# Compressed attention blocks from whole token rows: key and value of a head turned together, and a first layer in 64-row products

## The chip, the core and the metric

The kernel runs on one core of a Trainium2 chip as one program. The metric is the device time of one launch in microseconds (us). Matrix products and transposes run on TensorE (PE, its weight loads PEld), copies and element-wise work on VectorE (DVE) and ScalarE (ACT). Transfers are issued by SyncE (SP) and GpSimd (POOL) and carried by 16 DMA engines.

## What is computed

The kernel is one inference step of a hybrid decoder layer for a prompt of 256 tokens and a sample group of 8 sequences with 8 new tokens each: RMSNorm, one combined projection, sparse attention, a state space mixer, a gated MLP, an output projection and a mixture of experts. The change touches one piece of the sparse attention, the compression of the key and value rows:

```
def compress(rows, pos, w1, w2):
    n_cmp = (L - CMP_BLOCK) // CMP_STRIDE + 1            # blocks of 32 tokens, every 16
    idx = arange(n_cmp)[:, None] * CMP_STRIDE + arange(CMP_BLOCK)[None, :]
    blocks = rows[:, idx] + pos[:, None, :]
    flat = swapaxes(blocks, 2, 3).reshape(Bn, n_cmp, N_KV_HEADS, CMP_BLOCK * HEAD_DIM)
    return gelu(flat @ w1) @ w2
```

It is done for keys and for values (with weights of their own), for 4 heads of 64 values. A sample sequence has 2048 cached tokens in 16 pages of 128 tokens; a page in memory is (token, head, key or value, 64 values), so a token is one row of 512 floats (2 KB). `page_table` says which pages belong to a sequence.

## The kernel before

The program is a chain of phases, each a block that all engines enter and leave together. The ones that matter here, in order of time:

- `phase_norm_in` normalises the tokens and turns them. SP issues the loads of the tokens, of the constants, then of nine small feature tables into `feat_rows` (line 234; `cmp_pos` is the last), then the first four pieces of `w_in`. TensorE's first instruction (line 281) turns `feat_rows` and waits for all nine.
- `phase_project` streams `w_in` in 14 chunks of four pieces. ACT and DVE split each piece into a high and a low part, TensorE multiplies. SP issues first the replication of a bias table in memory (`bias_rep`, line 407, 3 MB read and written), then the pieces of `w_in` for the second chunk and on, in the same queue. POOL issues the odd pages of sequence 0 at the start of this phase, SP the even ones at its end, then `compress_weights`.
- `phase_compress` handles nine sequences one after the other: eight samples of 16 pages (8 tiles of 128 token pairs each) and then the prompt (1 tile). Two page buffers alternate; the load of sequence b waits until sequence b-2 has been turned.
- `phase_prompt_attention` follows. Its scores (line 874) are products with 64 rows that alternate between the two row halves of TensorE, each half writing a PSUM bank of its own.

How a page is loaded (lines 443 to 451): a page is split into even and odd tokens, one transfer for each. Partition p holds token pair p; in it, for each head and each of key and value, the 64 values of the even token stand beside the 64 of the odd one. So a transfer of 128 KB consists of 512 pieces of 256 bytes.

How a sequence is compressed on TensorE (lines 553 to 615), `kv` 0 for keys and 1 for values:

- `turn(q, 0)`: 8 groups of 4 transposes, each 128 pairs x (even and odd token's 64 key values); a group fills one of four PSUM banks, and DVE and ACT copy the groups in turn into `cmp_xT` (line 627). A group waits until the one four before it has been copied.
- `half_blocks(s, q, 0)`: 8 products of 128 rows (the 64 values of an even and of an odd token) with 128 columns of `w1` (first and second half of a 32-token block) and 512 moving columns (4 heads x 128 strides). In fp32 each is two instructions, so 16 records. They write bank 0 of `cmp_zps`.
- `second_layer(s-1)`, in three sequences the transposes of query and key heads, `turn(q, 1)`, `key_sums(s-1)`, `half_blocks(s, q, 1)` for values into bank 1.

After each half-block ACT moves the half that belongs to the next stride to other partitions (`move_half`, line 722) and DVE adds the two halves (`add_halves`, line 647): for keys in the middle of the sequence, for values at its end. In DVE's program the additions of a sequence's end stand ahead of the copies of the next sequence's first groups; in sequences 2 to 4 the work on the query heads (`head_pairs`) stands ahead of them.

Before sequence 0 TensorE computes the bias of the positions (line 599): 32 products of 128 rows with one moving column, 16 for keys and 16 for values; their sum must be copied by DVE before the first transpose.

## Time and profile before

| | |
|---|---|
| median of 3 runs | 1847.01 us (1842.51 to 1847.62) |
| profiled execution, span | 1848.2 us |
| TensorE busy | 1548.8 us, 84% |
| VectorE busy | 1154.3 us, 62% |
| ScalarE busy | 831.7 us, 45% |
| GpSimd busy | 255.0 us, 14% |
| DMA packets | 325268, of which under 512 bytes 193829 |
| mean granted TensorE clock | 0.896 |

The times are read as a sum of phases in order: a microsecond matters only where the engine that ends its phase last spends it. Busy times of pipelined matrix products overlap, so the time of a row of them is read from start to start. In the rows below, "idle before" names what the engine waited for just before the row, and the granted clock is 1.00 at 2.4 GHz and 0.50 at 1.2 GHz.

### The profile page before, as it was taken

The page shows a single profiled execution, that of the slowest core. Times are in us where ns is not written, and L with a number is a line of the kernel's source. Part 1 is how long each engine was busy: PE and PEld are TensorE (multiplying, and loading weights), DVE is VectorE, ACT ScalarE, POOL GpSimd, SP SyncE. Part 2 cuts the span into 40 slices and gives each one's busy share as a digit, 9 for nine tenths or more (in the row PEclk, how much of TensorE's full clock was granted, in tenths as well). Part 3 has the DMA queues.
Part 4 walks back from the last instruction along what each step waited for, and adds up shares of the span by engine and source line. Part 5 has one row for each costly group of instructions (what it writes and reads, how often), then busy time and mean ns, then how long its engine had stood idle before and what let it go on. Part 6 is the DMA issues. An engine that isn't in the chain of part 4 may idle for free. (4 is left out here: it accounts for less than half of the span.)

```text
span 1848.2 us, 28212 instructions
## 1 busy us (share of the span) xinstructions
PE 1548.8 (84%) x9312; PEld 1224.3 (66%) x9312; DVE 1154.3 (62%) x1673; ACT 831.7 (45%) x1079; POOL 255.0 (14%) x350
## 2 busy tenths in 40 slices
PE   3899999989968988877414599759999999999997
PEld 2799998555547765554302477547887787788786
DVE  4243342564323656656797734467899789889788
ACT  4132231343424634433202423435776677677575
POOL 0100002443110025654420000010000000000000
PEclk9999999999965769989657699869999999999999
DMA  5844458999633548996100563149999999999996
GB/s 161 227 145 132 144 143 147 176 160 150 91 80 62 212 85 187 212 206 166 22 0 4 160 228 127 66 153 324 354 358 319 336 367 325 346 376 331 324 366 251
DMA packets 325268, 370.73 MB, mean 201 GB/s; under 512 B 193829, under 2 KB 227906, under 8 KB 314834
## 3 DMA queue, kind: packets, MB, share of 16 engines
q1 hardware_dynamic: 309506, 326.66, 58.4%
q0 software_dynamic: 14544, 43.01, 10.3%
q8 instruction: 31, 0.51, 0.1%
q10 hardware_dynamic: 1152, 0.26, 0.1%
q14 instruction: 35, 0.29, 0.1%
HBM read 361.79 MB, written 19.47 MB: 206 GB/s over the span
## 5 line engine op out<-in xcount | busy, mean ns | idle before, releaser
L154 DVE TENSOR_TENSOR w_low<-w_raw,w_high 128x2048 fp32r<-128x2048 f32 x212 | 484.7, 2290 | 115.6 <-ACT w_high L150 115.0
L150 ACT CAST w_high<-w_raw 128x2048 fp32r<-128x2048 f32 x212 | 405.3, 1916 | 196.0 <-PE ex_A L161 98.0
L159 PE MATMUL ex_A<-w_high,ex_XT_high 128*128 128x512 f32 x512 | 204.5, 399 | 0.0
L160 PE MATMUL ex_A<-w_low,ex_XT_high 128*128 128x512 f32 x512 | 203.0, 397 | 0.0
L161 PE MATMUL ex_A<-w_high,ex_XT 128*128 128x512 f32 x512 | 202.8, 396 | 0.0
L159 PE MATMUL proj_acc<-w_in_high,hT_high 128*128 128x296 f32 x448 | 135.2, 302 | 14.0 <-DVE w_in_low L154 14.0
L450 POOL DMA_DIRECT2D cmp_pages<-in_cache_kv_cmp x128 | 87.6, 688 | 384.1 <-issue 384.1
L160 PE MATMUL proj_acc<-w_in_low,hT_high 128*128 128x296 f32 x448 | 135.1, 302 | 0.0
L161 PE MATMUL proj_acc<-w_in_high,hT_low 128*128 128x296 f32 x448 | 134.8, 301 | 0.0
L573 PE MATMUL cmp_zps<-cmp_xT,cmp_w1s 128*128 128x512 f32 (+1 forms) x288 | 119.4, 570 | 10.3 <-DVE cmp_xT L627 6.7
L154 DVE TENSOR_TENSOR w_in_low<-w_in_slot,w_in_high 128x1184 fp32r<-128x1184 f32 x56 | 76.5, 1390 | 80.2 <-ACT w_in_high L150 80.2
L159 PEld LDWEIGHTS ex_A<-w_high,ex_XT_high 128*128 128x128 f32 x512 | 97.3, 190 | 22.8
L161 PEld LDWEIGHTS ex_A<-w_high,ex_XT 128*128 128x128 f32 x512 | 97.1, 190 | 22.8
L160 PEld LDWEIGHTS ex_A<-w_low,ex_XT_high 128*128 128x128 f32 x512 | 97.1, 190 | 22.2
L159 PE MATMUL ex_Y<-w_high,ex_hT_high 128*128 128x512 f32 x256 | 105.9, 414 | 0.0
L150 ACT CAST w_in_high<-w_in_slot 128x1184 fp32r<-128x1184 f32 x56 | 64.9, 1185 | 85.7 <-PE proj_acc L341 58.5
L160 PE MATMUL ex_Y<-w_low,ex_hT_high 128*128 128x512 f32 x256 | 102.9, 402 | 0.0
L161 PE MATMUL ex_Y<-w_high,ex_hT 128*128 128x512 f32 x256 | 102.8, 402 | 0.0
L573 PEld LDWEIGHTS cmp_zps<-cmp_xT,cmp_w1s 128*128 128x128 f32 x288 | 52.9, 198 | 68.8 <-issue 53.8
L159 PEld LDWEIGHTS proj_acc<-w_in_high,hT_high 128*128 128x128 f32 x448 | 85.4, 191 | 14.5 <-DVE w_in_low L154 14.4
L160 PEld LDWEIGHTS proj_acc<-w_in_low,hT_high 128*128 128x128 f32 x448 | 85.5, 191 | 0.0
L161 PEld LDWEIGHTS proj_acc<-w_in_high,hT_low 128*128 128x128 f32 x448 | 85.4, 191 | 0.0
(526 smaller groups left out, 2819.4 us busy)
## 6 DMA issues: line engine op xcount, KB each, us to landing
w_raw<-in_expert_w SPq DMA_DIRECT2D x196, 1024.0 KB, 5.3
w_in_slot<-in_w_in SPq DMA_DIRECT2D x56, 592.0 KB, 4.9
cmp_pages<-in_cache_kv_cmp POOLq DMA_DIRECT2D x128, 128.0 KB, 7.7
cmp_pages<-in_cache_kv_cmp SPq DMA_DIRECT2D x128, 128.0 KB, 6.6
w_raw<-in_w_out SPq DMA_DIRECT2D x16, 1024.0 KB, 7.0
sel_k_rows<-in_cache_kv_sel POOLq DMA_DIRECT2D x64, 128.0 KB
sel_k_rows<-in_cache_kv_sel SPq DMA_DIRECT2D x64, 128.0 KB, 3.7
sel_v_rows<-in_cache_kv_sel SPq DMA_DIRECT2D x64, 128.0 KB, 3.6
```

The costliest lines, as they stand in the source:

```text
L150: return copy(high.bitcast(F32R), x)
L154: return dve.tensor_tensor(low.bitcast(F32R), x, high, ALU.subtract)
L159: pe.matmul(out, r(a_high), r(b_high), start=start, stop=False)
L160: pe.matmul(out, r(a_high), r(b_low), start=False, stop=False)
L161: return pe.matmul(out, r(a_low), r(b_high), start=False, stop=stop)
L450: eng.dma_start(view(m.cmp_pages[u][(j % 2) * 64:(j % 2) * 64 + 64, j // 2, r2 * HD:], (P, 8), (1, HD)), page[r2]).then_inc(m.cmp_pages_in ...
L573: mm = pe.matmul(view(zps[:, kv, :], (q.hb, NKV), (16, q.tiles), (1, 16)), m.w1[:, kv, rp, :], mov, start=(rp == 0), stop=(rp == 7))
```

## The change

A page comes as one transfer: partition p gets the two whole rows of token pair p, 4 KB in one piece (even token's 512 floats, then the odd one's). The prompt's rows come as one transfer too. In a page buffer, key and value of a head now stand side by side for one token, so a transpose gives 64 rows of keys over 64 rows of values for one token parity `r2`. The first layer therefore contracts 64 rows at a time: keys on the upper row half, values on the lower, alternating, and a sequence's half-blocks are split by token parity, not by key and value; both PSUM banks gather over the whole sequence and are complete at its end. `w1` keeps its size with another arrangement, the position bias becomes 2 x 32 products of 64 rows, and `cmp_pos` is loaded in two transfers of 64 columns (so ten feature transfers in all). The move and the addition of the first half go from the middle of a sequence to its end, and `values` on ACT follows `gelus` directly. TensorE waits for the additions of the sequence before only ahead of the first half-block of a sequence.

```
-                src = io[name]
-                sp.dma_start(frow[o:o + rows, :], dram(src, 0, (P, rows), (1, P))).then_inc(feat_in, 16)
+                if name == "cmp_pos":
+                    continue
+                sp.dma_start(frow[o:o + rows, :], dram(io[name], 0, (P, rows), (1, P))).then_inc(feat_in, 16)
+            o, rows = FEAT_AT["cmp_pos"]
+            for kv in range(2):
+                sp.dma_start(frow[o:o + rows, kv * HD:kv * HD + HD], dram(io["cmp_pos"], kv * rows * HD, (HD, rows), (1, HD))).then_inc(feat_in, 16)
...
-        page = io["cache_kv_cmp"][bass.ds(r, 1)].rearrange("n l (p q) h k d -> q p (n l h k) d", q=2)
-        for r2 in range(2):
-            eng.dma_start(view(m.cmp_pages[u][(j % 2) * 64:(j % 2) * 64 + 64, j // 2, r2 * HD:], (P, 8), (1, HD)),
-                          page[r2]).then_inc(m.cmp_pages_in[odd][u], 16)
+        page = io["cache_kv_cmp"][bass.ds(r, 1)].rearrange("n l (p q) h k d -> p (n l q h k d)", q=2)
+        eng.dma_start(m.cmp_pages[u][(j % 2) * 64:(j % 2) * 64 + 64, j // 2, :], page).then_inc(m.cmp_pages_in[odd][u], 16)
...
-            for r2 in range(2):
-                sp.dma_start(view(m.cmp_pages[0][:, 0, r2 * HD:], (P, 8), (1, HD)),
-                             dram(io["p_kv_cmp"], r2 * 512, (1024, P), (HD, 8), (1, HD))).then_inc(m.p_pages_in, 16)
+            sp.dma_start(m.cmp_pages[0][:, 0, :], dram(io["p_kv_cmp"], 0, (1024, P), (1, 1024))).then_inc(m.p_pages_in, 16)
...
-            def turn(q, kv):
+            def turn(q, r2):
...
-                        pair = q.pages[:, j, (h * 2 + kv) * P:(h * 2 + kv + 1) * P]
-                        mm = pe.transpose(out[:, c * P:(c + 1) * P], pair, m.const("by_pair"))
+                        key_value = q.pages[:, j, r2 * kv_flat + h * P:r2 * kv_flat + (h + 1) * P]
+                        mm = pe.transpose(out[:, c * P:(c + 1) * P], key_value, m.const("by_pair"))
...
-                if s:
-                    pe.wait_ge(summed, 2 * s - 1 + kv)
+                if s and r2 == 0:
+                    pe.wait_ge(summed, 2 * s)
                 for rp in range(8):
-                    mov = view(xT[:, rp * 16:], (q.tiles * P, NKV), (P, q.tiles), (1, 16))
-                    mm = pe.matmul(view(zps[:, kv, :], (q.hb, NKV), (16, q.tiles), (1, 16)), m.w1[:, kv, rp, :], mov,
-                                   start=(rp == 0), stop=(rp == 7))
-                mm.then_inc(halves, 1)
+                    for kv in range(2):
+                        mov = view(xT[rows[kv], rp * 16:], (q.tiles * P, NKV), (P, q.tiles), (1, 16))
+                        mm = pe.matmul(view(zps[:, kv, :], (q.hb, NKV), (16, q.tiles), (1, 16)), m.w1[rows[kv], 2 * rp + r2, :], mov,
+                                       start=(rp == 0 and r2 == 0), stop=(rp == 7 and r2 == 1))
+                        if rp == 7 and r2:
+                            mm.then_inc(halves, 1)
...
-                for n in range(16):
-                    col = FEAT_AT["cmp_pos"][0] + kv * 16 + n
-                    half = (n // 8) ^ kv
-                    mm = pe.matmul(kps[kv * HD:kv * HD + HD, 0:1], m.w1[:, kv, n % 8, half * HD:half * HD + HD],
-                                   m.feat[:, col:col + 1], start=(n == 0), stop=(n == 15))
+                for n in range(32):
+                    col = FEAT_AT["cmp_pos"][0] + n
+                    half = (n // 16) ^ kv
+                    mm = pe.matmul(kps[kv * HD:kv * HD + HD, 0:1], m.w1[rows[kv], n % 16, half * HD:half * HD + HD],
+                                   m.feat[rows[kv], col:col + 1], start=(n == 0), stop=(n == 31))
...
-                add_halves(s, q, 0)
                 if s:
                     keys(s - 1, seqs[s - 1])
...
                     head_pairs(HEADS_IN.index(s + 1))
+                add_halves(s, q, 0)
                 add_halves(s, q, 1)
...
                     gelus(s - 1, seqs[s - 1])
-                move_half(s, q, 0)
-                if s:
                     values(s - 1, seqs[s - 1])
...
+                move_half(s, q, 0)
                 move_half(s, q, 1)
```

## Rows read from the trace of the kernel before

**Rows 1.** First part of the page: busy time, share of the span, instructions.
```profile
PE 1548.8 (84%) x9312; PEld 1224.3 (66%) x9312; DVE 1154.3 (62%) x1673; ACT 831.7 (45%) x1079; POOL 255.0 (14%) x350
```

**Rows 2.** Windows, compression: stretch, length; busy by engine; clock, DMA share, GB/s.
```profile
325.00:350.00 25.00, 23.60 (x110) 14.37 (x111) 11.11 (x15) 8.31 (x14) 10.92 (x16) 1.00 1.19 176
```

**Rows 3.** Waits of TensorE in 300 to 530 us: total us, times, longest.
```profile
PE cmp_zps L573 <- DVE cmp_xT L627: 6.7, 8, 1.7
PE cmp_tps L553 <- DVE cmp_xT L627: 6.2, 8, 1.5
```

**Rows 4.** Timeline, end of sequence 0: start, duration, engine, line, operation, what, count, idle before.
```profile
331.96 1.91 PE L553 MATMUL cmp_tps<-cpack,cmp_pages 128*128 128x128 f32 x16
...
332.16 0.58 ACT L722 COPY cmp_late_half<-cmp_zps 64x512 f32<-64x512 f32 x1 [7.29 <-PE cmp_zps L573]
...
332.77 0.69 DVE L647 TENSOR_TENSOR cmp_pre<-cmp_zps,cmp_late_half 64x508 f32<-64x508 f32 x1 [8.23 <-ACT cmp_late_half L722]
...
333.50 1.29 DVE L627 COPY cmp_xT<-cmp_tps 128x512 f32<-128x512 f32 x2
...
334.25 1.97 PE L553 MATMUL cmp_tps<-cpack,cmp_pages 128*128 128x128 f32 x16 [0.37 <-DVE cmp_xT L627]
...
336.93 0.67 PE L573 MATMUL cmp_zps<-cmp_xT,cmp_w1s 128*128 128x512 f32 x1 [0.72 <-DVE cmp_xT L627]
```

**Rows 5.** Timeline of DVE, then of TensorE: end of sequence 3, with head work.
```profile
411.52 0.69 DVE L647 TENSOR_TENSOR cmp_pre<-cmp_zps,cmp_late_half 64x508 f32<-64x508 f32 x1
...
412.99 1.97 PE L553 MATMUL cmp_tps<-cpack,cmp_pages 128*128 128x128 f32 x16 [1.47 <-DVE cmp_xT L627]
```

**Rows 6.** Windows of line 573 alone (one half-block): PE, PEld, clock, DMA share, GB/s.
```profile
361.90:368.60 6.70, 6.62 (x16) 2.96 (x16) 1.00 1.18 178
```

**Rows 7.** Windows of line 874 alone (64-row scores), then timeline of TensorE.
```profile
630.40:633.60 3.20, 3.19 (x16) 2.55 (x16) 0.50 0.48 202
...
603.70:604.20 0.50, 0.48 (x4) 0.46 (x6) 1.00 0.00 0
...
563.34 0.37 PE L885 MATMUL pa_X<-kc_p,qkT 64*128 64x15 f32 x1
563.51 0.42 PE L874 MATMUL pa_S<-qkT 64*128 64x128 f32 x1
```

**Rows 8.** Position bias: timeline of TensorE; windows of line 599; windows of all.
```profile
301.78 4.84 PE L599 MATMUL cmp_kps<-feat,cmp_w1s 128*64 128x1 f32 x64 [1.57 <-PEq L396]
...
303.90:306.50 2.60, 2.60 (x27) 2.60 (x25) 0.50 0.82 192
...
306.80:310.70 3.90, 3.83 (x18) 3.83 (x19) 1.40 (x3) 0.71 (x2) 3.18 (x5) 0.50 1.17 186
```

**Rows 9.** Waits of TensorE in 0 to 302 us; timeline of SP: last feature transfer.
```profile
PE norm_tps L281 <- DMA feat_rows<-in_cmp_pos: 16.8, 1, 16.8
PE proj_acc L159 <- DVE w_in_low L154: 14.0, 2, 9.1
...
7.23 0.32 SPq L234 DMA_DIRECT2D feat_rows<-in_cmp_pos  x1
```

**Rows 10.** Windows before the second chunk of w_in; timeline of ACT there.
```profile
51.00:63.00 12.00, 12.00 (x90) 11.87 (x88) 0.00 (x0) 0.00 (x0) 3.82 (x6) 1.00 1.05 242
...
66.00:72.00 6.00, 0.00 (x0) 0.00 (x0) 1.25 (x1) 1.95 (x2) 0.00 (x0) 0.70 1.07 340
...
69.54 1.18 ACT L150 CAST w_in_high<-w_in_slot 128x1184 fp32r<-128x1184 f32 x1 [24.33 <-DMA w_in_slot<-in_w_in]
```

**Rows 11.** The prompt's half-blocks: timeline of TensorE, first; windows, second.
```profile
517.25 2.18 PE L573 MATMUL cmp_zps<-cmp_xT,cmp_w1s 128*128 128x64 f32 x16 [1.68 <-DVE cmp_xT L627]
...
524.30:527.50 3.20, 3.20 (x17) 3.20 (x16) 1.65 (x1) 1.51 (x2) 0.00 (x0) 0.50 0.00 0
```

**Rows 12.** Timeline of TensorE: from a 128-row half-block to a 64-row product.
```profile
393.73 1.45 PE L573 MATMUL cmp_zps<-cmp_xT,cmp_w1s 128*128 128x512 f32 x3
395.11 1.09 PE L584 MATMUL cmp_vps<-cmp_w2s,cmp_gelu 64*127 64x64 f32 x8
```

More of the change, by code:

```diff
@@ L279, in _ @@
             pe.wait_ge(const_in, 16)
-            pe.wait_ge(feat_in, 16 * len(FEAT))
+            pe.wait_ge(feat_in, 16 * (len(FEAT) + 1))
             pe.transpose(tps[:, 0, :NFEAT], frow[:], C("ident")[:NFEAT, :NFEAT]).then_inc(feat_turned, 1)
@@ L458, in compress_weights @@
             col = (half ^ kv) * HD
-            sp.dma_start(m.w1[:, kv, :, col:col + HD],
-                         dram(io["cmp_w1"], (kv * 2048 + half * 1024) * HD, (HD, P), (P * HD, 8), (1, HD))).then_inc(m.cmp_w_in, 16)
+            sp.dma_start(m.w1[kv * HD:kv * HD + HD, :, col:col + HD],
+                         dram(io["cmp_w1"], (kv * 2048 + half * 1024) * HD, (HD, HD), (HD * HD, 16), (1, HD))).then_inc(m.cmp_w_in, 16)
     sp.dma_start(m.w2[:], dram(io["cmp_w2"], 0, (HD, P), (1, HD))).then_inc(m.cmp_w_in, 16)
@@ L545, in bank @@
                 return tps[:, n % 4, :]
-            def turn(q, kv):
+            def turn(q, r2):
                 for g in range(q.tiles):
-                    out = bank(q.first[kv] + g)
+                    out = bank(q.first[r2] + g)
                     for c in range(4):
                         h, j = divmod(4 * g + c, q.tiles)
-                        pair = q.pages[:, j, (h * 2 + kv) * P:(h * 2 + kv + 1) * P]
-                        mm = pe.transpose(out[:, c * P:(c + 1) * P], pair, m.const("by_pair"))
+                        key_value = q.pages[:, j, r2 * kv_flat + h * P:r2 * kv_flat + (h + 1) * P]
+                        mm = pe.transpose(out[:, c * P:(c + 1) * P], key_value, m.const("by_pair"))
                     mm.then_inc(turned, 1)
@@ L563, in turn_heads, with half_blocks @@
                     mm.then_inc(turned, 1)
-            def half_blocks(s, q, kv):
-                done = q.first[kv] + q.tiles
+            def half_blocks(s, q, r2):
+                done = q.first[r2] + q.tiles
                 pe.wait_ge(stored_v, (done + 1) // 2)
                 pe.wait_ge(stored_a, done // 2)
-                if s:
-                    pe.wait_ge(summed, 2 * s - 1 + kv)
+                if s and r2 == 0:
+                    pe.wait_ge(summed, 2 * s)
                 for rp in range(8):
-                    mov = view(xT[:, rp * 16:], (q.tiles * P, NKV), (P, q.tiles), (1, 16))
-                    mm = pe.matmul(view(zps[:, kv, :], (q.hb, NKV), (16, q.tiles), (1, 16)), m.w1[:, kv, rp, :], mov,
-                                   start=(rp == 0), stop=(rp == 7))
-                mm.then_inc(halves, 1)
+                    for kv in range(2):
[4 more added lines that the diff above has]
+                            mm.then_inc(halves, 1)
             def second_layer(s, q):
@@ L604, in _ @@
                 if s == PROMPT:
-                    pe.wait_ge(m.p_pages_in, 32)
+                    pe.wait_ge(m.p_pages_in, 16)
                 else:
                     for odd in range(2):
-                        pe.wait_ge(m.cmp_pages_in[odd][s % 2], (s // 2 + 1) * (16 * NPG))
+                        pe.wait_ge(m.cmp_pages_in[odd][s % 2], (s // 2 + 1) * (8 * NPG))
                 turn(q, 0)
@@ L2712, in decoder_step @@
             sbr = lambda n, sh: pages.enter_context(nc.sbuf_tensor(n, sh, F32, side="right"))
-            m.w1, m.w2 = sbr("cmp_w1s", [P, 2, 8, P]), sbr("cmp_w2s", [P, HD])
+            m.w1, m.w2 = sbr("cmp_w1s", [P, 16, P]), sbr("cmp_w2s", [P, HD])
             m.cmp_pages = [sbr("cmp_pages0", [P, 8, 2 * NKV * 2 * HD])]
```

## The prediction

> **What bounds the kernel now.** The first part of the page comes first [rows 1]: TensorE is busy 84% of the span, no other engine near it. But that is a mean over phases, so the stretch of the change is opened next. In the compression (302 to 530 us) the windows show TensorE busy in 23.6 of 25 us, at full clock, while the DMA engines are full too (share 1.19), at only 176 GB/s [rows 2]. Two resources are near their limit, and the waits say which one sets the pace: TensorE's longest waits are for DVE's copies into `cmp_xT`, 6.7 and 6.2 us in all, and no wait for a page is among them [rows 3]. So in this phase the 256-byte transfers are slow but hidden, and saving them buys nothing there. TensorE and, at a sequence's seams, DVE are what counts.
>
> The timeline of a seam shows how [rows 4]. TensorE starts the next sequence's transposes at 331.96, ACT moves the last half at 332.16, DVE adds it at 332.77, and only at 333.50 can DVE copy the first transposed group. TensorE has four banks, waits 0.37 us for the fifth, and reaches the half-block at 336.93 after 0.72 us more. DVE's chain from the addition on is unbroken, so what is put ahead of it moves the half-block by as much.
>
> Then I looked at where the pages meet other transfers. TensorE's largest wait outside the start is 14.0 us for split pieces of `w_in`, 9.1 of it at once [rows 9]; ACT waited 24.33 us for that piece to land, until 69.54 [rows 10]. The piece is queued behind the bias replication, and the same DMA engines carry POOL's eight odd pages of sequence 0.
>
> **The change, part by part.** I sum against the profiled span, 1848.2 us, and carry the sum to the median, 1847.0, which lies 1.2 us below.
>
> *Early pages.* Eight pages of 262,144 bytes are 2.1 MB in pieces of 256 bytes. From 51 to 63 us the engines were full (share 1.05) and moved 242 GB/s x 12 us = 2.9 MB; from 66 to 72 us, with rows of 1.2 KB, they moved 340 GB/s at the same share [rows 10]. At that rate the 2.9 MB take 8.5 us, 3.5 less, and `w_in` lands so much earlier. The wait is 9.1 us, so all of it would be TensorE's. Other end: 0, if the replication, which reads and writes memory, is the limit itself; below that, a loss of 1 us if larger pieces hold the engines longer between its packets. I take -3.0, nearest to the row of 66 us, since whole rows go to SBUF there too. The Trainium skill, DMA: Bandwidth & Descriptors, Specifications, puts line rate at 512 bytes and more and HBM at some 358 GB/s for a core. By that estimate the pages take 5.9 us and the other 0.8 MB 2.4, so 3.7 us would be saved and the sum below be 0.7 lower; no run here shows that limit.
>
> *One feature transfer more.* TensorE's first instruction waits 16.8 us, for the last of these transfers [rows 9]. One more small transfer: +0.3, from 0 to 0.6, about what SP takes to issue one (0.32) [rows 9].
>
> *Position bias.* 64 records of 64 columns and one moving column take 4.84 us, with nothing beside them on TensorE; they become 128 [rows 8]. Each costs as much with 64 rows: its time is the load and the start, not the rows. At half clock, where the second part of them ran, 27 took 2.6 us, about 0.1 each; in the first part, at full clock, 37 took 2.1, under 0.06. So 64 more cost 3.7 to 6.8 us. Most will fall behind the clock's drop: +6.3. The transposes behind them start at half clock, which here lasted 3.9 us more [rows 8] and cost about half of that; with a longer stretch of light work ahead of it I add 0.6 (0 to 1.9).
>
> *First layer.* A half-block is 16 records of 0.43 us from start to start, 6.62 us busy [rows 6]. It becomes 32 records of 64 rows with the same 512 moving columns. The price hangs on whether the two row halves run side by side. The trace shows this very pattern in the prompt's scores: 16 records of 64x256, alternating halves and banks, in 3.2 us at 1.2 GHz [rows 7]. One after the other, 256 fp32 columns in one record (half of the 0.43 us of 512, and twice that at half clock) need 0.43 us, 6.8 us for 16. So two run at once. In the same group, records of line 885 on one half and of line 874 on the other start between one another. At full clock four such records fit in 0.5 us [rows 7]. So first-layer time stays: 0, from 0 to +1.3 (0.08 for a first load per half-block). Weight loads are hidden: one takes under 0.2 us (2.96 for 16), two of them less than 0.43 [rows 6].
>
> Ahead of each 64-row group TensorE changes its form. From a 128-row half-block to the 64-row second layer, the next start came 0.52 us after the last, not 0.43 [rows 12], so a change costs 0.1. The Trainium skill, TensorEngine Tiling (Array Packing), Key Properties, says that changing the tiling mode drains TensorE. With two changes more per sequence this rule would add 8 x 2 x 0.1 = 1.6 us to the sum. By the rows it adds nothing, since both lie where TensorE waits for DVE's copies anyway (0.72 us ahead of the half-block) [rows 4].
>
> *The seams.* Move and addition of the first half now stand at the end. ACT's second move (0.58) runs beside DVE's first addition. DVE does two additions ahead of the first copy. One addition takes 0.73 us until the next begins (332.77 to 333.50) [rows 4]; behind the head work it is the same (411.52, then a wait of 1.47 on TensorE) [rows 5]. Nothing covers it: the half-block hangs on DVE's chain. Eight seams: +5.8, from +3 to +7. What leaves the middle of the sequence buys nothing; there second layer and transposes keep TensorE going. The new wait for both additions ahead of a half-block is over long before, since they end two copies earlier in the same DVE program. `values` ahead of the copies on ACT waits for the same second layer as before: 0. GpSimd issues half as many transfers, off the path: 0.
>
> *The prompt and the end.* The prompt's half-blocks, 64 moving columns, took 2.18 us the first time and 3.2 at half clock the second [rows 11]. With a longer wait ahead, the first may run at half clock: up to +1.3; if 32 loads do not hide behind so short products, up to +6. I take +0.9. The last addition adds 0.2.
>
> Sum: -3.0 + 0.3 + 6.3 + 0.6 + 0 + 5.8 + 0.9 + 0.2 = +11.1 us. Span 1859.3, median 1858.1: **1858 us**, 0.6% slower.
>
> **The rivals.**
>
> *A, the position bias costs nothing (not slower).* Its two groups, keys and values, lie on different row halves and different columns. If TensorE runs them side by side as it does in rows 7, the doubled count takes the old 4.84 us. Sum 11.1 - 6.3 = +4.8: 1851.8, within 0.3%. It decides as soon as TensorE looks further ahead than the 32 products (64 records) by which the second group stands behind the first. Against it: here a later record is seen to start only a few records ahead of its turn [rows 7].
>
> *B, the early wait closes.* If sequence 0's pages are what holds `w_in` back altogether, all 9.1 us go [rows 9]: 6.1 more than counted, +5.0: 1852.0, within 0.3%. It decides when the piece lands by 60 us, not 69.5. Against it: the replication alone must still pass first.
>
> *C, the halves do not run at once* (the change doesn't do what it says). 16 half-blocks x 16 records x 0.43 = +110, the prompt +5: about 1973. Rows 7 speak against it plainly; what differs is 512 columns and sums kept over 16 products.
>
> *D, the clock falls at the seams.* Three seams with head work wait 1.5 us now [rows 5], then 2.2. If the clock drops there, each costs what it costs behind the position bias, 1.9 us [rows 8]: +6, 1864. For it: the drop at the prompt's seam (1.68 us of waiting, then half clock) [rows 11]. Against: none dropped in the compression before.
>
> **How the numbers follow.** A measurement of this kernel can tell about 0.3%, 5.5 us, from no change. Forecast 0.70, A 0.10, B 0.08, C 0.04, D 0.05, and 0.03 for a gain that I do not see. Faster takes those 0.03 and 0.01 of A and B together; same is the rest of A and B and 0.03 of the forecast (early pages at -3.5 with the position bias at 3.7); slower the rest: 0.04, 0.20, 0.76. The range goes down to A and B, less the 3 us by which the runs shown lie apart, 1848, and up to the forecast with the high ends of its costs (7 at the seams, 6 in the prompt, 0 early) and D's place: 1868. Left out are C and a clear gain.
>
> **What would show it.** Right: 32 records of line 573's successor in about 6.9 us; a wait of about 1.1 us where 0.37 stands in rows 4, and the half-block 0.7 later; the position bias near 11 us; the piece of `w_in` landing near 66.5 us; the DMA share in the compression well below 1 with no change of pace. Wrong: half-blocks of 13 us (C), a position bias of 5 us (A), no wait near 63 us (B), or a seam that is no longer than before, in which case DVE's chain was not what I read.

## The result and the profile after

The changed kernel takes 1865.46 us (median of 5 runs, 1858.11 to 1868.99) against 1847.01 us before: 1.0092 times as long, 95% interval 1.0066 to 1.0119. In a second set of runs, beside 1847.36 us before, the same kernel took 1860.75 us (6 runs, 1856.55 to 1865.89), ratio 1.0065 (1.0041 to 1.0089). The median of the eleven runs together is 1860.8 us, so the change costs some 14 us, 0.75%. The profiled execution has a span of 1863.5 us, 15.3 more than before, and these 15.3 us can be laid out along the trace.

Two lines of the page of the kernel after, busy time and transfers:

```profile
PE 1557.7 (84%) x9664; PEld 1236.9 (66%) x9664; DVE 1154.1 (62%) x1673; ACT 829.4 (45%) x1079; POOL 200.4 (11%) x286
...
DMA packets 259892, 370.74 MB, mean 199 GB/s; under 512 B 124261, under 2 KB 158306, under 8 KB 249458
```

Beside [rows 1], GpSimd has lost 55 us and the DMA queues 65,000 packets: the change does what it says. TensorE is busy 9 us more. Where these lie is read from start to start, before against after:

| point on TensorE | before | after | difference |
|---|---|---|---|
| last product of the projection starts | 299.91 | 300.07 | +0.2 |
| first half-block of sequence 0 starts | 313.20 | 318.57 | +5.4 |
| first half-block of the prompt starts | 517.25 | 531.52 | +14.3 |
| first product of the prompt attention starts | 534.20 | 548.09 | +13.9 |
| end of the program | 1848.20 | 1863.54 | +15.3 |

So nothing was won early, 5.2 us went at the position bias, 8.9 us between the first sequence and the prompt; the prompt gave 0.4 back, and 1.4 us went behind it. These last 1.4 us come with the execution: in the second profile of the same kernel (after2, below) the stretch from the prompt attention to the end took 1313.9 us, against 1314.0 before the change.

*Early.* TensorE's waits in 0 to 302 us, then two windows (as in rows 10) and ACT's timeline at the same place, all of the kernel after:

```profile
PE norm_tps L285 <- DMA feat_rows<-in_cmp_pos: 16.6, 1, 16.6
PE proj_acc L159 <- DVE w_in_low L154: 12.7, 2, 7.7
```

```profile
51.00:63.00 12.00, 12.00 (x90) 11.98 (x89) 0.00 (x0) 0.00 (x0) 0.00 (x0) 1.00 1.04 281
...
63.00:66.00 3.00, 0.64 (x5) 0.39 (x3) 0.00 (x0) 0.00 (x0) 0.00 (x0) 1.00 1.10 182
```

```profile
68.69 1.18 ACT L150 CAST w_in_high<-w_in_slot 128x1184 fp32r<-128x1184 f32 x1 [23.74 <-DMA w_in_slot<-in_w_in]
```

The whole rows do move faster (281 GB/s where [rows 10] had 242), but once the pages are through (the last landed at 63.4 us), the replication alone fills the engines at 182 GB/s, and the piece of `w_in` lands 0.85 us earlier, not 3. The wait is 7.7 us in place of 9.1 [rows 9]; it begins later, as the granted clock rose at 49.28 and not at 47.88 us, and after the wait it stood at 0.50 until 76.59 in place of 75.18. The sum of it all is +0.2. That is one execution. In the six profiles with these same early transfers (after, after2, x_heads, x_pos, x_seam2, x_kvouter) the piece landed between 67.27 and 69.00 us, so 0.5 to 2.3 us earlier than in the one profile before, and the last product of the projection started between 0.2 us later and 1.7 us earlier.

*Position bias.* Timeline of TensorE, and the windows of line 601 alone:

```profile
301.93 10.60 PE L601 MATMUL cmp_kps<-feat,cmp_w1s 64*64 64x1 f32 x128 [1.56 <-PEq L400]
```

```profile
301.90:305.20 3.30, 3.27 (x57) 3.30 (x57) 1.00 0.62 202
305.30:312.40 7.10, 7.10 (x73) 7.10 (x71) 0.50 1.03 241
```

128 records one after the other, 0.057 us each at full clock and 0.097 at half, as in [rows 8]: 10.60 us in place of 4.84. The transposes behind them start at half clock as before and reach the half-block in 5.80 us, not 6.33, so the first half-block is 5.2 us later, not 5.8.

*First layer.* The window of one half-block, line 574 alone; then the row of the kernel before that shows the size of the products in the first window of [rows 7]:

```profile
355.70:362.40 6.70, 6.70 (x32) 3.42 (x32) 1.00 0.85 196
...
630.41 3.79 PE L874 MATMUL pa_S<-qkT 64*128 64x256 f32 x16
```

32 records in the time of the 16 of [rows 6]: the row halves run side by side. From first to last start a half-block takes 6.55 us, 6.51 before.

*Seams.* The timeline at the end of sequence 0, as in rows 4:

```profile
337.19 1.96 PE L553 MATMUL cmp_tps<-cpack,cmp_pages 128*128 128x128 f32 x16
...
337.26 1.19 ACT L724 COPY cmp_late_half<-cmp_zps 64x512 f32<-64x512 f32 x2 [7.28 <-PE cmp_zps L574]
...
337.88 1.40 DVE L649 TENSOR_TENSOR cmp_pre<-cmp_zps,cmp_late_half 64x508 f32<-64x508 f32 x2 [8.23 <-ACT cmp_late_half L724]
...
339.31 1.29 DVE L629 COPY cmp_xT<-cmp_tps 128x512 f32<-128x512 f32 x2
...
340.06 1.97 PE L553 MATMUL cmp_tps<-cpack,cmp_pages 128*128 128x128 f32 x16 [0.90 <-DVE cmp_xT L629]
...
342.75 7.14 PE L574 MATMUL cmp_zps<-cmp_xT,cmp_w1s 64*128 64x512 f32 x32 [0.72 <-DVE cmp_xT L629]
```

From TensorE's first transpose to DVE's first copy it was 1.54 us (331.96 to 333.50) and is 2.12, to the half-block 4.97 and 5.56: two additions stand where one stood, and the half-block is 0.59 us later. The wait ahead of it is 0.72 us as before.

*Seams with head work.* The timeline at the ends of sequences 2 and 3; then windows, of the compression and after this last seam and the next:

```profile
392.39 1.97 PE L553 MATMUL cmp_tps<-cpack,cmp_pages 128*128 128x128 f32 x16 [2.02 <-DVE cmp_xT L629]
...
416.62 1.96 PE L553 MATMUL cmp_tps<-cpack,cmp_pages 128*128 128x128 f32 x16
420.61 3.02 PE L553 MATMUL cmp_tps<-cpack,cmp_pages 128*128 128x128 f32 x16 [2.03 <-DVE cmp_xT L629]
424.36 8.15 PE L574 MATMUL cmp_zps<-cmp_xT,cmp_w1s 64*128 64x512 f32 x28 [0.72 <-issue]
```

```profile
330.00:355.00 25.00, 23.26 (x142) 15.34 (x142) 10.82 (x15) 7.67 (x13) 4.12 (x8) 1.00 0.69 169
...
421.40:428.10 6.70, 5.98 (x21) 3.68 (x21) 1.29 (x2) 3.17 (x4) 0.00 (x0) 0.50 0.97 254
452.10:455.40 3.30, 3.04 (x15) 2.64 (x13) 1.56 (x3) 0.81 (x2) 0.00 (x0) 0.50 1.02 242
```

Where [rows 5] had a wait of 1.47 us, it is 2.03 (at the next seam 1.99), and behind these two waits the granted clock stands at 0.50, 1.2 GHz, for 6.8 and 3.4 us (from 421.34 and from 452.06). Behind the wait of 2.02 us at the end of sequence 2 it did not fall. The 16 transposes behind the wait at 420.61 take 3.02 us, not 1.97, the half-block after them 8.4 from its first start to its last in place of 6.55, so this fall costs 2.9 us; the second costs 1.4. In the kernel before, the clock stayed at 1.00 from 310.7 to 518.9 us. The first of these windows is the answer to [rows 2]: DMA share 0.69 in place of 1.19, with TensorE as busy (23.26 of 25 us, 23.60 before).

### The profile page after: what moved, and what is told of

Same layout as the page of the kernel before. It is cut to its first block and busy times, and to the rows that moved or that the text cites. A ratio compares the mean times of both kernels' runs of the same rounds, so it can differ in the third digit from the quotient of the medians.

```text
span 1863.5 us, 28533 instructions
## 1 busy us (share of the span) xinstructions
PE 1557.7 (84%) x9664; PEld 1236.9 (66%) x9664; DVE 1154.1 (62%) x1673; ACT 829.4 (45%) x1079; POOL 200.4 (11%) x286
## 5 line engine op out<-in xcount | busy, mean ns | idle before, releaser
L159 PE MATMUL proj_acc<-w_in_high,hT_high 128*128 128x296 f32 x448 | 135.8, 303 | 12.7 <-DVE w_in_low L154 12.7
L574 PE MATMUL cmp_zps<-cmp_xT,cmp_w1s 64*128 64x512 f32 (+1 forms) x576 | 121.8, 574 | 11.1 <-DVE cmp_xT L629 5.8
L574 PEld LDWEIGHTS cmp_zps<-cmp_xT,cmp_w1s 64*128 64x128 f32 x576 | 61.1, 197 | 64.3 <-issue 48.1
L453 POOL DMA_DIRECT2D cmp_pages<-in_cache_kv_cmp x64 | 33.2, 519 | 445.2 <-issue 445.2
```

Source lines behind the costliest of these rows:

```text
L159: pe.matmul(out, r(a_high), r(b_high), start=start, stop=False)
L453: eng.dma_start(m.cmp_pages[u][(j % 2) * 64:(j % 2) * 64 + 64, j // 2, :], page).then_inc(m.cmp_pages_in[odd][u], 16)
L574: mm = pe.matmul(view(zps[:, kv, :], (q.hb, NKV), (16, q.tiles), (1, 16)), m.w1[rows[kv], 2 * rp + r2, :], mov, start=(rp == 0 and r2 == 0 ...
```

## The experiments

Each is named by its label; times are medians, beside runs of the kernel before on the same chip (1846.4 to 1847.4 us). Runs of one kernel lie up to 16 us apart, so a few us are read from the trace, at the place in question, and the median says whether they reach the end.

### after2: the changed kernel again

No edit.

> The changed kernel once more, on the chip of the three others, so that they have their own reference. Its five runs lay at 1858 (two) and 1865 to 1869 (three). Theory: what parts them is the clock of TensorE at the seams behind the head work, where the profile shows two falls to 1.2 GHz (421 and 452 us) that cost some 4.4 us together. So an execution near 1858 should show no fall between 316 and 530 us, one near 1866 two or three. Rival: the falls come anyhow, and the spread arises in later phases: then the compression takes as long in both.

Measured: 1860.75 us. Its profile (span 1864.0) has the falls of the clock at the same two seams, 421.07 to 427.90 and 451.79 to 458.62 us, and none at the seam before, where the wait is 2.02 us again. But both profiled executions of this kernel are long ones, 1865.46 and 1865.89 us. No run near 1858 was profiled, so the theory that such a run has no fall stays untested. For it speaks the mean granted clock of each run: 0.899 in the two runs at 1858 us, 0.890 to 0.894 in the three from 1865 us on. This mean does not say at which place the clocks differ.

### x_heads: the head work ahead of the keys' norm

```
                 store_turned(dve, dve.tensor_copy, q, 1, 0, stored_v)
+                if s + 1 in HEADS_IN:
+                    head_pairs(HEADS_IN.index(s + 1))
                 if s:
                     norm_keys(s - 1, seqs[s - 1])
...
-                if s + 1 in HEADS_IN:
-                    head_pairs(HEADS_IN.index(s + 1))
                 add_halves(s, q, 0)
```

(The lines go ahead of `norm_keys`, in DVE's program.)

> DVE does the head work ahead of the keys' norm, in time in which it waits for ACT's root, so that it is over before the seam. Theory (the seams of sequences 2 to 4 hang on DVE, and the clock falls because TensorE waits 2.3 us there): those three waits come down to the 1.2 us of a plain seam, 1.1 us each, and the clock no longer falls in the compression: 3.3 + 4.4 = 7.7 us less than the changed kernel's profiled 1863.5, and five runs closer together. Rival (the falls have nothing to do with the length of the wait): 3.3 us less, falls still there.

Timeline of TensorE at the ends of sequences 2 and 3, then windows:

```profile
392.34 1.97 PE L553 MATMUL cmp_tps<-cpack,cmp_pages 128*128 128x128 f32 x16 [2.15 <-DVE cmp_xT L629]
...
419.44 1.97 PE L553 MATMUL cmp_tps<-cpack,cmp_pages 128*128 128x128 f32 x16 [0.90 <-DVE cmp_xT L629]
```

```profile
421.00:428.00 7.00, 6.28 (x32) 3.39 (x32) 0.69 (x1) 2.74 (x4) 0.00 (x0) 1.00 0.98 255
...
320.00:520.00 200.00, 183.77 (x1112) 119.44 (x1110) 98.17 (x138) 76.99 (x122) 24.74 (x48) 1.00 0.53 129
```

At two of the three seams the wait goes from 2.03 and 1.99 to 0.90 us, and the clock stays at 1.00 through the compression: the span is 1857.6, 5.9 less. At the first seam the wait stays: there DVE's head work itself waited for ACT's roots until 383.03, so the keys' norm behind it still stood ahead of the additions. In this profile the falls are gone with the waits. The median, 1857.92 us (12 runs, 1853.96 to 1865.09), is only 2.8 lower than after2, and the runs lie as far apart as before. The other 3 us lie in the choice of execution: the profiled one is 4.7 us above the median in the changed kernel and 1.6 here. So 2.8 is what the runs show, and the profile does not show that the falls explain the spread of the runs. That the wait of 2.15 us at 392.34 drops nothing shows, as the 2.02 us in the changed kernel did, that a wait of this length alone doesn't decide.

### x_pos: position products of keys and values in turn

```
-            for kv in range(2):
-                for n in range(32):
+            for n in range(32):
+                for kv in range(2):
...
-                    mm = pe.matmul(kps[kv * HD:kv * HD + HD, 0:1], ...
+                    mm = pe.matmul((kps, vps)[kv][kv * HD:kv * HD + HD, 0:1], ...
```

(The values go to another PSUM bank, `vps`, so DVE copies the two halves of the sum one by one.)

> The position bias with keys and values in turn, product by product, the values in another PSUM bank; the same 128 records. Theory (TensorE starts a later record on a free row half only when it stands a few records ahead, so the two groups one after the other could not overlap): side by side now, 10.4 us become about 5.2, and the kernel is 5 us faster than the changed one. Rival (these records are bounded by their issue, one after another whatever the half): 10.4 us stay, no change.

The windows of line 601 alone:

```profile
300.10:302.50 2.40, 2.30 (x79) 2.33 (x80) 1.00 0.63 224
302.60:305.20 2.60, 2.60 (x52) 2.57 (x49) 0.50 0.91 243
```

79 records in 2.30 us at full clock, 0.029 each, half of the 0.057 above; at half clock 0.050 in place of 0.097. The 128 records take 4.8 us from first to last start, 5.5 less. Median 1856.06 us (9 runs, 1848.30 to 1863.75), 4.7 below after2. Products on the two row halves run side by side when they stand next to each other, here also in banks of their own. Order and bank are changed together; that the order alone keeps such products apart is shown by x_kvouter, where the banks are separate in either order, and x_best pairs them in one bank, on column halves. On row halves in one bank no run tests it.

### x_seam2: the first addition of a seam twice

```
+                dve.tensor_tensor(view(twice[rows[0], :], (q.blocks, NKV), (1, q.blocks)), view(zps[rows[0], 0, :], (q.hb, NKV), (1, q.blocks)),
+                                  view(late[rows[0], 1:], (q.hb, NKV), (1, q.blocks)), ALU.add)
```

(Its result goes to a buffer that nothing reads.)

> The first of the two additions at the end of each sequence is done twice, the second time into a buffer that nobody reads. Theory (nothing covers DVE's work ahead of the first copy): 0.6 to 0.7 us more per seam, 5 to 6 us in all, the wait behind the fourth group 1.9 us at a plain seam, and one more fall of the clock, up to 10 us in all. Rival (the seam is set by TensorE's banks or ACT's copies, and DVE has room): under 2 us.

Timeline of DVE, then of TensorE, at the end of sequence 0:

```profile
337.70 0.68 DVE L649 TENSOR_TENSOR cmp_pre<-cmp_zps,cmp_late_half 64x508 f32<-64x508 f32 x1 [8.23 <-ACT cmp_late_half L726]
338.30 0.67 DVE L714 TENSOR_TENSOR cmp_pre_twice<-cmp_zps,cmp_late_half 64x508 f32<-64x508 f32 x1
338.98 0.69 DVE L649 TENSOR_TENSOR cmp_pre<-cmp_zps,cmp_late_half 64x508 f32<-64x508 f32 x1
339.70 1.29 DVE L629 COPY cmp_xT<-cmp_tps 128x512 f32<-128x512 f32 x2
```

```profile
340.45 1.97 PE L553 MATMUL cmp_tps<-cpack,cmp_pages 128*128 128x128 f32 x16 [1.47 <-DVE cmp_xT L629]
```

The wait goes from 0.90 to 1.47 us (1.9 was expected): one more addition, 0.57 us more, with nothing to hide it. Additions that follow each other start 0.60 and 0.68 us apart, less than the 0.73 that the prediction read from the addition to a copy. Median 1870.15 us (1866.72 to 1875.71), 9.4 above after2: 8 x 0.57 = 4.6 at the seams, and besides the clock now falls at all three seams with head work (395, 426 and 457 us), not at two.

### x_kvouter: eight key products, then eight value products

```
-                for rp in range(8):
-                    for kv in range(2):
+                for kv in range(2):
+                    for rp in range(8):
```

> The changed kernel with the loops of a half-block's first layer exchanged: eight key products of row half 0, then eight value products of row half 1, in place of one of each in turn. The work is the same. My theory: TensorE starts a record on the free row half only when it stands a few records behind the one that runs (the position bias, where the second group stands 32 products behind, ran one after the other at twice its time). So here the halves no longer run side by side but at the middle: a half-block of 32 records of about 0.43 us, 12 to 13.5 us from start to last in place of 6.55, and 16 of them and those of the prompt make the program about 100 us longer, some 1960. The rival: the halves run side by side whatever stands between them; then half-blocks stay near 6.6 us and the time near that of the changed kernel, 1855 to 1868.

Timeline of TensorE, one half-block; then windows of line 574 alone, within its keys and at the passage to the values:

```profile
336.56 12.36 PE L574 MATMUL cmp_zps<-cmp_xT,cmp_w1s 64*128 64x512 f32 x32 [0.77 <-ACT cmp_xT L629]
```

```profile
337.90:339.60 1.70, 1.70 (x5) 0.75 (x4) 1.00 0.99 270
341.70:343.40 1.70, 1.70 (x9) 1.08 (x8) 1.00 1.08 231
```

1945.64 us (one run): 85 more than the changed kernel. A half-block takes 12.36 us in place of 7.14, and 11.77 from first to last start in place of 6.55, just under the 12 that were expected. Nearly twice as many records as elsewhere lie at the passage from keys to values: the first value record starts at 341.795, beside the 13th of 16 key records at 341.789. So here TensorE starts a product on the free row half when it stands about four records (two products) behind the one that runs, and no further. This fits the position bias, where the second group stood 64 records behind the first and ran after it, and the changed half-blocks, which run side by side.

### x_split: the changed kernel with 256-byte pieces

```
-        page = io["cache_kv_cmp"][bass.ds(r, 1)].rearrange("n l (p q) h k d -> p (n l q h k d)", q=2)
-        eng.dma_start(m.cmp_pages[u][(j % 2) * 64:(j % 2) * 64 + 64, j // 2, :], page).then_inc(m.cmp_pages_in[odd][u], 16)
+        page = io["cache_kv_cmp"][bass.ds(r, 1)].rearrange("n l (p q) h k d -> k p (n l q h) d", q=2)
+        for k in range(2):
+            eng.dma_start(view(m.cmp_pages[u][(j % 2) * 64:(j % 2) * 64 + 64, j // 2, k * HD:], (P, 8), (1, HD)),
+                          page[k]).then_inc(m.cmp_pages_in[odd][u], 16)
```

> The changed kernel with its layout and its compute, but each cached page brought as two transfers of 256-byte pieces, keys and values apart, as before: the transfers of the change undone by themselves. My theory: whole rows buy nothing in the compression, where no wait for a page was among TensorE's longest; the DMA share there goes back near 1.2 (after the change it is well below 1) with the same sequence periods, 25.6 us plain, and the early wait for w_in goes back from 7.7 to about 9.1 us, of which the clock's later rise gives most back. Time within 2 us of the changed kernel's, 1858 to 1866 for the median. The rival: the pieces cost something that the waits did not show (packets in the way of other transfers, twice as many issues on GpSimd): then it is 4 us or more slower, and periods or waits in the compression are longer by 0.3 us or more a sequence.

ACT's timeline at the second chunk of `w_in`, the window of the compression, and TensorE's timeline at the end of sequence 3:

```profile
70.02 1.18 ACT L150 CAST w_in_high<-w_in_slot 128x1184 fp32r<-128x1184 f32 x1 [25.01 <-DMA w_in_slot<-in_w_in]
```

```profile
330.00:355.00 25.00, 22.61 (x137) 14.49 (x136) 10.46 (x15) 7.74 (x13) 10.88 (x16) 1.00 0.99 151
```

```profile
423.16 1.97 PE L555 MATMUL cmp_tps<-cpack,cmp_pages 128*128 128x128 f32 x16 [2.03 <-DVE cmp_xT L631]
```

1865.92 us (4 runs, 1858.92 to 1874.71): 0.5 us above the first set of runs of the changed kernel and 5.2 above the second, so with four runs 16 us apart the median can't tell the theory (within 2 us) from the rival (4 us or more). The rival also asked for longer periods or waits in the compression, and the trace shows none. With the pieces the DMA share goes from 0.69 to 0.99, the plain sequences take the same 25.6 us, and the piece of `w_in` lands 1.3 us later (70.02 and 68.69; 1.0 to 2.7 over the six profiles). So by the traces whole rows are worth some 1 to 3 us early and nothing in the compression; the cost of the change lies in the layout. The last line has the same wait of 2.03 us as the changed kernel had at this seam, but here the 16 transposes behind it took 1.97 us, not 3.02: the clock did not fall. It did at the next seam, at 452.5.

### x_late: the early odd pages held back

```
         def _(pool):
+            pool.wait_ge(z.low, 24)
             load_compress_pages(pool, m, io, 0, 1)
```

(`z.low` counts the pieces of `w_in` that DVE has split; the pages are issued from 144.6 us on, not from 41.8.)

> The changed kernel with the eight odd pages of sequence 0 held back by GpSimd until later in the first phase, so that nothing runs beside the bias replication. It measures what these pages cost there at all. My theory: the replication is itself the limit once it is alone, so the piece of w_in lands only some us earlier and the wait of 7.7 us near 63 us shrinks to between 3 and 6; the clock, which rose 1.4 us later in the changed kernel, gives part of it back: 0 to 4 us gained, 1857 to 1864. The rival (early wait closes): with the pages gone the wait goes under 1 us, and the program gains 6 us or more: 1856 or less. A second rival: the pages are then late for sequence 0 and its first half-block waits for them.

TensorE's waits in 0 to 302 us, and ACT's timeline:

```profile
PE proj_acc L159 <- DVE w_in_low L154: 8.2, 2, 5.0
```

```profile
63.61 1.18 ACT L150 CAST w_in_high<-w_in_slot 128x1184 fp32r<-128x1184 f32 x1 [18.62 <-DMA w_in_slot<-in_w_in]
```

The waits for `w_in` go from 12.7 to 8.2 us in all; the longest that is left, 5.0, is that of the first chunk, so at the second chunk 3.2 stay of 7.7. The piece lands 5.1 us earlier and the projection ends 4.9 us earlier. So the eight pages cost 5 us there even as whole rows, and the replication alone costs the other 3: from issue to landing it took 27.7 us before, 27.1 after the change and 22.0 here. Median 1859.53 us (6 runs, 1855.32 to 1862.49): 1.2 us below after2 and 5.9 below the first set, so the runs don't tell how much of the 4.9 arrives. Beside the profile of after, 2.7 us are given back before the prompt attention: the clock falls a third time, in the middle of sequence 5 (461.07 us), which makes that half 1.7 us longer, and the prompt loses 1. Beside the profile of after2 nothing is: x_late ends the projection 4.3 us earlier and starts the prompt attention 4.2 us earlier. No wait for the later pages shows.

### x_all: the three repairs on the changed kernel

The edits of x_heads, x_pos and x_late together.

> The changed kernel with the three repairs at once: position products of keys and values in turn, head work ahead of the keys' norm on DVE, early odd pages held back. My theory: they add up. Late pages brought the end of the projection 4.9 us forward by the profile, the products in turn 5 us, heads first 4.4 us where the clock fell: 14.3 off a changed kernel of 1861 to 1865, some 1849, so between 1846 and 1852; what is left against the kernel before is then the extra addition at the seams (0.6 x 8) and twice the position products. With whole rows no wait for a page shows at sequence 1, which starts some 10 us earlier than in the changed kernel. The rival: the repairs hide one another (a wait for the pages at sequence 1, or falls of the clock elsewhere give the gain back): 1855 or more.

The window of line 602 alone (the position bias), and TensorE's timeline at the prompt:

```profile
295.80:299.00 3.20, 3.16 (x109) 3.19 (x110) 1.00 0.70 216
```

```profile
514.13 3.68 PE L575 MATMUL cmp_zps<-cmp_xT,cmp_w1s 64*128 64x64 f32 x32 [2.21 <-DVE cmp_xT L630]
```

1846.58 us (12 runs, 1841.88 to 1852.03), ratio to before 1.0005 (0.9988 to 1.0022). The repairs add up: 14 us below after2, as large as the loss of the change. The position bias takes 4.14 us from first to last start, less than the 4.60 that the kernel before took for half as many records.

### x_best and x_hl: the same repairs on the kernel before

Both have head work first and the early pages held back, on the kernel before; x_best has the position products in turn as well (there on two column halves of the same rows):

```
-            for kv in range(2):
-                for n in range(16):
+            for n in range(16):
+                for kv in range(2):
```

> The kernel before (128-row half-blocks, 256-byte pieces) with three things that the runs so far point to: head work ahead of the keys' norm on DVE, position products of keys and values in turn, here on the two column halves of the same rows, and the early odd pages held back. My theory: heads are worth 0.5 us at each of three seams (no fall of clock was there to be saved), 1.5 in all; the position products pair as they did on the row halves: 64 records in about 2.7 us in place of 4.6, 2 us; the early pages 0 to 4 us. Sum 3.5 to 7.5: 1840 to 1844. [...]

> The kernel before with head work first and late early pages, but the position products as they were. In the kernel that also had the products in turn, sequence 1 waited 4.2 us for its pages, at 327.3, about 32 us after the projection's end, and the clock fell there. In the kernel before sequence 1 starts 32 us after the projection's end, too. My theory: the pieces of 256 bytes land just in time in the kernel before, so 2.8 us saved ahead of sequence 1 buy nothing; without them the wait for pages is under 1.5 us, the clock does not fall there, and the time is the same or up to 4 us lower, 1836 to 1840. The rival: holding back the early pages is what made sequence 1's late; then the wait of some 4 us stays, now longer by nothing that was saved: 1842 or more.

Timeline of TensorE in x_best, position bias and start of sequence 1, and the window behind it:

```profile
295.73 2.03 PE L600 MATMUL cmp_kps<-feat,cmp_w1s 128*64 128x1 f32 x64 [1.57 <-PEq L396]
...
327.31 6.53 PE L554 MATMUL cmp_tps<-cpack,cmp_pages 128*128 128x128 f32 x32 [4.22 <-DMA cmp_pages<-in_cache_kv_cmp]
```

```profile
326.50:333.10 6.60, 5.79 (x27) 5.79 (x28) 2.08 (x3) 1.55 (x3) 2.94 (x5) 0.50 1.20 182
```

Waits of the weight loads in 318 to 335 us in x_hl, then its prompt:

```profile
PEld cmp_tps L554 <- DMA cmp_pages<-in_cache_kv_cmp: 0.2, 1, 0.2
```

```profile
509.52 2.00 PE L574 MATMUL cmp_zps<-cmp_xT,cmp_w1s 128*128 128x64 f32 x16 [1.68 <-DVE cmp_xT L628]
```

x_best takes 1839.79 us (8 runs; 0.9965, 0.9946 to 0.9983), x_hl 1838.67 us (12 runs; 0.9962, 0.9944 to 0.9980). Both are faster than both kernels of this case, by 0.35 and 0.38% against the one before, and their intervals lie below 1. In x_best the position bias runs in pairs too (2.03 us where [rows 8] have 4.84), but sequence 1 then waits 4.22 us for its pages and the clock falls during that wait (326.29). In x_hl, which reaches sequence 1 some 3 us later, the pages are 0.2 us late. The landings in the traces say the same: the last page of sequence 1 landed at 330.9 us in the kernel before, 1.0 ahead of its first transpose (331.96), and 0.4 ahead in x_hl. So the theory for x_hl held: in the kernel before the 256-byte pages of sequence 1 arrive just in time, and what is saved between their issue at the start of the phase and this point is lost to them. Not all of the 4.22 us is that: in x_best the pages also took longer, 29.2 us from SP's first issue to the last landing, against 27.3 in x_hl and 26.7 before. GpSimd had begun with the pages of sequence 2 3.2 us earlier than in x_hl; whether that held them up was not tested. With whole rows no such wait appears (x_late, x_all).

x_all and x_hl differ in the layout, and x_all has the position products in turn besides: 7.9 us between the medians. Their traces show 4.3 us at the eight seams (from the prompt's first half-block back to that of sequence 0: 206.5 and 202.2 us) and 5.4 us in the prompt, where x_all waits 2.21 us, not 1.68, and ran at half clock from 514.07 on, while x_hl kept the full clock until 520.15.

## Why the prediction was right, and where not

The forecast was +11.1 us on the span and 1858; the trace has +15.3, the runs 1865.5 and 1860.8. By its own steps:

| step | foretold | measured |
|---|---|---|
| early pages and one feature transfer more | -2.7 | +0.2 |
| position bias and the low clock behind it | +6.9 | +5.2 |
| first layer (within the seams' row) | 0 | +0.04 a half-block |
| eight seams | +5.8 | +4.5 |
| falls of the clock at seams with head work (rival D) | 0 | +4.4 |
| prompt and end | +1.1 | -0.4 |
| later phases | 0 | +1.4 |
| sum | +11.1 | +15.3 |

The seams and the falls are told apart by the seam without a fall in the same trace (6.68 us from first transpose to half-block at the end of sequence 2). The profile of after2 gives, in the same order, -0.5 and +5.3, then +10.4 for seams and falls together, +0.7 and -0.1: +15.8 in all. So the early part, the falls, the prompt and the later phases move by up to 1.5 us from one execution to the next, and the position bias does not.

The mechanisms held that the sign hangs on. The row halves run side by side, so C fell (6.70 us for 32 records), and x_kvouter shows what holds it up: the order of the products. The position bias is serial, so A fell; the reason given, that a record starts only a few records ahead of its turn, is what x_kvouter shows. The prediction did not name that both groups also write one bank; x_pos changed order and bank at once, so on row halves the part of the bank stays open. The prediction added 0.6 us for the low clock behind the bias, and 0.5 was given back there. DVE's addition at the seam is paid in full; its size was read as the 0.73 us from an addition to a copy, while two additions follow each other in 0.57 to 0.60.

Two terms failed, both towards slower, by 2.9 and 4.4 us; the position bias, the seams and the prompt came out 4.5 lower together. So the forecast lies close partly because its errors took each other away.

*The early pages.* The step took the rate of the window from 66 us, -3.0, where its own other end, 0, came closer (+0.2 here, up to -1.7 in the other profiles): "if the replication, which reads and writes memory, is the limit itself". The windows show that it is, 182 GB/s at a share of 1.10 once the pages are through, and x_late that B fell as well: without the pages 3.2 us of the wait stay. The estimate from the Trainium skill (DMA: Bandwidth & Descriptors, Specifications) would have taken 0.7 us more off; the piece landed 0.85 us earlier, and at most 2.3 in the six profiles, so the measurement decides against it here: the estimate counts the bytes, and not what the replication holds.

*The clock.* D was given 0.05 and came true at two seams of three. The prediction argued against it that the clock did not fall in the compression before. But there the wait was 1.47 us; the prompt's 1.68, which it named too, did precede a fall, and 2.03 lies beyond both. That is no rule either, since a wait of 2.02 us in the same trace had no fall behind it. D's price, 1.9 us a seam, gives 3.8 for two, against 4.4: its size was right and its chance was not.

*Changes of form.* The drain of the Trainium skill (TensorEngine Tiling (Array Packing), Key Properties), at the 0.1 us of [rows 12], would have added 1.6 us. The trace agrees that a change costs something. The last record of a half-block and what follows it: to the transposes, after and before the change; to the second layer, after it:

```profile
325.12 0.59 PE L574 MATMUL cmp_zps<-cmp_xT,cmp_w1s 64*128 64x512 f32 x1
325.64 0.33 PE L553 MATMUL cmp_tps<-cpack,cmp_pages 128*128 128x128 f32 x1
...
319.71 0.59 PE L573 MATMUL cmp_zps<-cmp_xT,cmp_w1s 128*128 128x512 f32 x1
320.14 0.38 PE L553 MATMUL cmp_tps<-cpack,cmp_pages 128*128 128x128 f32 x2
...
349.26 0.62 PE L574 MATMUL cmp_zps<-cmp_xT,cmp_w1s 64*128 64x512 f32 x2
349.72 0.22 PE L586 MATMUL cmp_vps<-cmp_w2s,cmp_gelu 64*127 64x64 f32 x1
```

From the last start of a 64-row half-block to the 128-row transposes it is 0.52 us, where two forms alike had 0.43. But from a half-block to the 64-row second layer it is now 0.43 (349.29 to 349.72) in place of the 0.52 of [rows 12]. So 0.09 us are paid at a place of the sequence where none were, and 0.09 are gone at another. Of the two new changes ahead of half-blocks, one lies under the wait of 0.72 us, the same before and after; at the other, from the key sums to the half-block, 0.71 us stand where 0.67 stood. The sum grew by some 0.3 us at most, not 1.6.

*The prompt.* (The 3.2 us read from [rows 11] are the length of the window; from first to last start the second half-block took 3.1.) The high end, +6, fell: the prompt's first half-block, 32 records at 531.52, took 2.00 us, as its 16 records did in x_hl; where it took 3.68 (x_all), it was the clock.

One reading was right and still too short: "the 256-byte transfers are slow but hidden". Hidden by how much is told by the landings. The last page of sequence 1 landed 1.0 us before TensorE's first transpose of it, those of the other sequences 3 us and more; after the change it is 12 us and more, and from SP's first issue to the last landing sequence 1 takes 18.9 us, not 26.7. That margin is what whole rows buy, and no term of the sum could show it, since nothing else in the change made use of it.

What stays open: why the clock falls after a wait of 2.03 us at one seam and not after 2.02 at the seam before, nor after the same wait at the same seam in x_split, nor after 2.15 in x_heads; and where the runs of one kernel, up to 16 us apart, differ, since only one execution of each is profiled.

## What to carry to other kernels

Products on free row or column halves run at once only if they stand next to each other in the program: a loop that takes one group first and then the other is nearly serial, and exchanging two loops about halves it (x_pos) or doubles it (x_kvouter). Work of another engine that moves to a seam is paid there in full, and a wait that grows past those already seen may cost the clock besides, so put independent work (here the head work) ahead of the chain that the seam hangs on. "Hidden" needs a margin beside it: compare the landing of the last transfer with the first use before you say that transfers cost nothing, and before you count a gain ahead of them. A profile is one execution: ask how far it lies from the median before you set its sum beside that of another.

## What the runs showed of the hardware

- A product on a free row half started when about four records (two fp32 products) were left ahead of it, and not sooner (x_kvouter, first value record beside the 13th of 16 key records). Products of one moving column in pairs on the two row halves, in separate banks, took 0.029 us a record at full clock, alone 0.057; on two column halves of the same rows, in one bank, it was as good (64 records in 2.03 us, x_best).
- After a 64-row half-block the first 128-row transpose started 0.52 us behind the last record, where two products of one form stood 0.43 apart: a change of form cost some 0.09 us.
- A transfer from memory to memory of 3 MB held the 16 engines at a share of 1.10 with only 182 GB/s, so faster transfers beside it brought the piece behind it forward by 0.5 to 2.3 us only; taking them away altogether brought 6.0 (69.54 us before, 63.54 in x_hl).
- The granted clock went to 0.50 behind waits of 2.03 and 1.99 us within a phase that is otherwise busy, and stayed there for 6.8 and 3.4 us; the two cost 2.9 and 1.4 us. Behind waits of 2.02 (after), 2.03 (x_split) and 2.15 us (x_heads) it did not fall.
